# Two masked evictions moved behind the join of the inverse and the attention outputs on VectorE

### What is the reference?

```python
def step(S, inp):
    r_t, w_t, k_t, v_t, a_t, b_t = inp
    sa = jnp.einsum('bhij,bhj->bhi', S, a_t)
    S = S * w_t[:, :, None, :] + sa[..., None] * b_t[:, :, None, :] + v_t[..., None] * k_t[:, :, None, :]
    y = jnp.einsum('bhij,bhj->bhi', S, r_t) if emit else None
    return S, y
```

### What does the change do?

The masking of "ak" and that of "rb" and "rk" become one function again, `take_keys`, called once for each job. For jobs 0 to 3 and 5 to 7 VectorE's instructions and their order stay as they are. For job 4 the two "ak" maskings, which stood ahead of `join(0)` and `take_outputs()`, now stand behind them, and the wait of VectorE for its own emptying of oT 1 goes.

```diff
@@ -2095,14 +2095,12 @@
-            def mask_tokens(n):
+            def take_keys(n):
+                side = "up" if n % 2 == 0 else "lo"
                 if n:
                     vec.wait_ge(*when_full(("akv", n - 1)))
                 for g in range(2):
-                    masked(key_m[:, 4 * g:4 * g + 4], ("ak", n, g), ("up", "lo")[n % 2] + "_strict")
-
-            def mask_reads(n):
-                side = ("up", "lo")[n % 2]
+                    masked(key_m[:, 4 * g:4 * g + 4], ("ak", n, g), side + "_strict")
                 if n >= 4:
                     for g in range(2):
                         masked(out_keys(n)[:, 4 * g:4 * g + 4], ("rb", n, g), side + "_incl")
@@ -2243,7 +2241,7 @@
-            mask_tokens(0)
+            take_keys(0)
             scaled(1)
             turn_blocks(0)
             for t in range(4):
@@ -2251,7 +2249,7 @@
             for n in range(1, 4):
                 decayed(n + 1)
                 rates(n + 1)
-                mask_tokens(n)
+                take_keys(n)
                 scaled(n + 1)
                 turn_blocks(n)
                 if n == 1:
@@ -2385,12 +2383,10 @@
                 if n < 7:
                     decayed(n + 1)
                     rates(n + 1)
-                mask_tokens(n)
                 if n == 4:
                     join(0)
                     take_outputs()
-                    vec.wait_ge(*when_empty(("oT", 1)))
-                mask_reads(n)
+                take_keys(n)
                 if n < 7:
                     scaled(n + 1)
                     reads_scaled(n + 1)
```

### Where does the old version spend its time?

How to read it: one execution, slowest core, us unless ns; L and a number is a source line. 1 busy time by engine, 2 the same in 40 slices (tenths; PEclk the granted TensorE clock), 3 DMA queues, 4 the chain that set the end, 5 groups by cost and what they waited for, 6 DMA issues and landing times.

```text
span 1195.9 us, 15595 instructions
## 1 busy us (share of the span) xinstructions
PE 1131.4 (95%) x6191; PEld 787.1 (66%) x6191; DVE 645.7 (54%) x1360; ACT 337.4 (28%) x786; POOL 112.4 (9%) x107
## 2 busy tenths in 40 slices
PE   4899999979878999999999999999999999999997
PEld 2444857657778686556478888644555488888543
DVE  3222315766997965798226666631698135665400
ACT  2212223765643224225121121200525112112100
POOL 0000101110120011161000000100360000000000
PEclk9799999998888989999999999999999999999999
DMA  9722342000003202742248443434432354454410
GB/s 356 271 71 78 121 141 76 1 1 1 2 1 100 98 11 71 281 141 71 71 120 277 141 141 141 163 119 142 160 121 71 98 184 141 142 166 173 154 35 35
DMA packets 96666, 140.06 MB, mean 117 GB/s; under 512 B 12207, under 2 KB 63058, under 8 KB 96466
## 3 DMA queue, kind: packets, MB, share of 16 engines
q1 hardware_dynamic: 96228, 138.94, 34.2%
q10 hardware_dynamic: 366, 0.13, 0.0%
HBM read 138.01 MB, written 1.05 MB: 116 GB/s over the span
## 4 chain that ended last, share of the span: by engine, by line
PE 75%; DVE 17%; ACT 3%; DMA 2%; issue 2%; SPq 0%; POOL 0%; DVEq 0%; ACTq 0%
PE bank L1335 25%; PE bank L1354 13%; PE bank L825 12%; PE bank L480 2%; PE bank L473 2%; PE bank L1163 2%; DMA ring<-in_ada_w 2%; DVE work L2594 2%; DVE work L2589 1%; PE bank L1153 1%; PE bank L1044 1%; PE bank L1097 1%; PE bank L619 1%; DVE rot L2574 1%; DVE ring L2159 1%
## 5 line engine op out<-in xcount | busy, mean ns | idle before, releaser
L1335 PE MATMUL bank<-work,ring 128*128 128x256 f32 x1024 | 222.7, 379 | 0.0
L1335 PEld LDWEIGHTS bank<-work,ring 128*128 128x128 f32 x1024 | 194.2, 190 | 26.2
L825 PE MATMUL bank<-work,ring 128*128 128x256 f32 (+1 forms) x432 | 141.0, 485 | 2.4 <-ACT work L1405 2.4
L1354 PE MATMUL bank<-ring,work 128*128 128x512 f32 x288 | 124.2, 592 | 0.0
L825 PEld LDWEIGHTS bank<-work,ring 128*128 128x128 f32 x432 | 82.7, 194 | 56.0 <-issue 49.4
L1853 ACT ACTIVATE work<-work,prm 128x256 f32<-128x256 f32 x88 | 48.0, 593 | 250.5 <-DVE work L2734 224.0
L1354 PEld LDWEIGHTS bank<-ring,work 128*128 128x128 f32 x288 | 54.7, 190 | 68.0 <-issue 67.4
L2726 DVE TENSOR_TENSOR work<-bank,turned 128x512 f32<-128x512 f32 x44 | 30.4, 692 | 112.0 <-PE bank L1335 111.9
L1335 PE MATMUL bank<-work 128*128 128x256 f32 x384 | 83.9, 379 | 0.0
L1335 PEld LDWEIGHTS bank<-work 128*128 128x128 f32 x384 | 73.0, 190 | 9.9
L2744 DVE SCALAR_TENSOR_TENSOR work<-work,prm 128x256 f32<-128x256 f32 x176 | 77.1, 480 | 4.2 <-ACT work L1853 2.6
(11 more groups left out here) (454 smaller groups left out, 1759.7 us busy)
## 6 DMA issues: line engine op xcount, KB each, us to landing
ring<-in_w_up SPq DMA_DIRECT2D x32, 1024.0 KB, 7.7
ring<-in_w_in SPq DMA_DIRECT2D x24, 1024.0 KB, 7.7
ring<-in_w_down SPq DMA_DIRECT2D x16, 1024.0 KB, 6.0
ring<-in_ada_w SPq DMA_DIRECT2D x12, 1024.0 KB, 11.0
work<-in_w_up SPq DMA_DIRECT2D x12, 1024.0 KB, 7.7
ring<-in_w_out SPq DMA_DIRECT2D x10, 1024.0 KB, 6.2
work<-in_w_in SPq DMA_DIRECT2D x4, 1024.0 KB, 8.5
work<-in_w_down SPq DMA_DIRECT2D x4, 1024.0 KB, 6.0
```

The source lines that it names most:

```text
L825: ins = mm(b[0:rows, 0:toks], wt[:, k, off:off + rows], hT[:, k, 0:toks], start=(k == 0), stop=(k == KD - 1))
L1335: ins = mm(b[:, SEQ * half:SEQ * half + SEQ], wt[:, KD * half + k, P * j:P * j + P], xnT[:, k, :], start=(k == 0), stop=(k == KD - 1))
L1354: ins = mm(acc[2 * t + j][:, :], actT[:, k, P * t:P * t + P], wt[:, q, 512 * j:512 * j + 512], start=(k == 0), stop=(k == FB - 1))
```

### How long did it take before?

| | before |
|---|---|
| median of 3 executions | 1197.72 us (1195.99 to 1198.05) |
| the profiled execution's own time | 1197.72 us |
| its span in the trace | 1195.9 us |
| TensorE (PE) busy | 1131.4 us, 95% |
| VectorE (DVE) busy | 645.7 us, 54% |
| ScalarE (ACT) busy | 337.4 us, 28% |
| chain that ended last | PE 75%, DVE 17%, ACT 3%, DMA 2%, issue 2% |

### What was predicted before the run?

An alternation of TensorE and VectorE was taken to set the end, through job 4's L619 and the masking. Token loads 2.25 us later, less 0.33 us given back, made +1.9 us: 1199.6 us, range 1196.9 to 1201.7 us.

### What happened to the run time?

The kernel now needs 0.84% more time.

| | before | after |
|---|---|---|
| median of 5 executions each, taken together | 1198.05 us (1195.99 to 1198.62) | 1209.45 us (1202.99 to 1210.11) |
| ratio, with its 95% interval | | 1.0084 (1.0061 to 1.0105) |
| the profiled execution's own time; its span | 1197.72 us; 1195.9 us | 1204.26 us; 1202.3 us |
| its mean granted clock of TensorE | 0.972 | 0.968 |

So the change was slower by 11.4 us by these medians. Both kernels, executed again and again, spread over more than 10 us, and the five executions of before above lie near the bottom of its spread, as the experiments show.

The account below looks back on a forecast made before the run.

Parts of the forecast that it names:

- no change beyond 0.2%: The whole kernel's time staying within 0.2% of before, given a chance of 0.64; slower by more had 0.30.
- the mechanism and its place: In job 4, token loads (L609) wait for the "ak" masking and start at 323.9 instead of 321.65 us, 2.25 us later.
- the terms of the sum: On job 4's chain to L619: 2.25 us later token loads, less 0.33 us from a removed wait, making +1.9 us.
- The twelve token loads: TensorE's 12 loads for L609 take 1.92 us, as before, and end at about 325.8 us.
- a wait for a bank of the attention outputs: Ahead of L619, rb 1's wait for the bank of oT 0 is gone and gives back 0.33 us.
- the chain's delay: From L619 through VectorE's masking to about 352 us no slack was found, so delaying L619 delays the end: +1.9 us.
- The term for the clock: Further on, slack or TensorE's clock might absorb the added wait, helping reach about 1196.5 us; faster by over 0.2%: chance 0.06.

### Why was the prediction wrong, point by point?

The prediction was 1199.6 us (1196.9 to 1201.7), +1.9 us, and most likely no change beyond 0.2%. The first measurement was 1209.45 us, 11.4 us above before; all executions together make it 5.1 us, 0.42%, more than twice the forecast and just above the +4.0 us that the range allowed.

**The main cause.** The change lets VectorE empty two PSUM banks of job 4's keys only after the join and the attention outputs. TensorE's next transposes (the tokens) need these banks and stand idle for 1.7 to 2.3 us, job 4's read products come 2.5 us later, and TensorE spends more of the whole kernel at the low one of its two granted clocks (1.2 and 2.4 GHz). Over 95 executions of before and 60 of the changed kernel the mean time is 1202.4 and 1207.5 us, a difference of 5.1 us (plus or minus 1.0, 95%), and the mean granted clock, as a share of 2.4 GHz, is 0.9702 and 0.9656. In the two sets in which the kernels ran in turn on one chip the difference is 6.0 us (plus or minus 2.2) and 3.9 us (plus or minus 2.0). A clock of 0.9656 means 83 us of the span at 1.2 GHz ((1 - 0.9656) x 2 x the span), 0.9702 means 71.5 us. In a straight-line fit through all 218 executions of seven kernels, each with its own offset, one us more at the low clock costs 0.45 us, so these 11.5 us carry 5.2 us, and at equal clock the two kernels are 0.1 us apart (plus or minus 0.7). The fit doesn't part the wait from the low clock that comes with it; that more time at the low clock accompanies the whole loss is shown, that it would vanish without the low clock is not.

The page "TensorE: Matmul & The Clock Gate" of the Trainium skill, section "HAM oscillation — how this bites in real kernels", puts the penalty at half of the time spent at the low clock. The 0.45 measured here (plus or minus 0.03) is a little below that.

**Right: the mechanism and its place.** The prediction named the banks and the wait of the tokens for the key maskings. In three traces of the changed kernel the tokens wait 1.73 to 2.34 us, ended by the masking, and their loads start 1.50, 2.14 and 2.15 us later, counted from the start of job 4's corner matmuls, than before, where 2.25 us was forecast. With the tokens taken to other banks and VectorE's order kept, eight of the twelve didn't wait for VectorE; the ratio to before was 1.0008 (0.9976 to 1.0039), but by means the kernel was 2.5 us above before (plus or minus 2.7), which shows neither a loss nor that the loss was gone. From the corner matmuls to the read maskings the time was 6.9 and 7.5 us in two traces of before and 9.3, 10.4 and 9.5 us in three of after: +2.5 us, where +1.9 was forecast.

**Wrong: the terms of the sum.** The twelve token loads were taken at the 1.92 us of before, and the read products behind them at nothing more. Both depend on the clock. The twelve matmuls took 2.57 us and twice 2.82 us behind the gap, and 1.69 us with the gap filled by unused work; but in before they took 1.95 us in one trace and 2.73 us in the other, with no gap. From the first load of the read products to their masking it was 1.3 us in both traces of before, and 1.9, 2.1 and 1.2 us in the changed kernel. And 0.33 us was said to be given back because a wait for a bank of the attention outputs would be gone; the trace after still has 0.33 us of idle time ahead of the read products' loads, put down to nothing but issue, and the second trace of before has 0.29 us there although that bank had been emptied over 2 us earlier. That term was a reading of a coincidence in time.

**Wrong: that only the chain's delay counts.** The step that failed most was to take the delay of the chain for the whole cost, and TensorE's clock for something that could only absorb it. The term for the clock was put at nothing, and more time at the low clock goes with the whole 5.1 us. Of 95 executions of before 40 were under 1201 us, of the changed kernel's 60 none. A part of it falls over 100 us behind the change, in TensorE's work from the first matmul of line L811 to the first of L1163: 53.1 and 57.8 us in two traces of before, 56.4, 60.2 and 56.4 us in three of the changed kernel. So there before can be as slow as the changed kernel, and the 53.1 against 56.4 us of the first pair of traces is in part the little low clock that this one trace of before had there.

**Wrong: the base and its width.** The forecast added to 1197.72 us, the median of three executions within 2.1 us, and made the range 4.8 us wide. Before alone spreads from 1195.07 to 1209.66 us, and two traces of it have spans of 1195.9 and 1205.1 us. The mean of the first five executions of before was 1197.7 us, 4.7 us below its mean over 95; that of the first five after was 1208.2 us, 0.7 us above its own. Hence the measured 11.4 us (10.5 us by means) is 5.1 us of the change and some 5.4 us of which executions were drawn. Only 22 of 95 were under 1198.7 us, as all of the first five were, so executions taken together seem not to be independent; why is open, and it makes the plus or minus 1.0 above a lower bound. The changed kernel again, beside before, gave 1.0047 (1.0019 to 1.0075) and 1.0027 (1.0005 to 1.0049).

**Open.** Whether the additional time at the low clock comes from the gap itself or from the work coming later. The kernels side by side, with the mean time above that of before run in turn with each:

| kernel | tokens idle, in its traces | read masking behind the corner matmuls | mean above before |
|---|---|---|---|
| before | none | 6.9, 7.5 us | |
| before, four additions on VectorE ahead of the read maskings | none | 8.0, 7.2 us | 0.7 ± 2.9, 1.3 ± 1.9 us |
| changed, tokens in other banks | 1.26 us for four of twelve | 8.2 us | 2.5 ± 2.7 us |
| changed, gap filled with unused transposes | 0.21 us | 8.4 us | 3.0 ± 2.0 us |
| key maskings between join and outputs | 0.55 us | 8.8 us | 2.2 ± 2.0 us |
| changed, second and third trace | 1.73, 1.73 us | 10.4, 9.5 us | 6.0 ± 2.2, 3.9 ± 2.0 us |
| changed, 1.3 us more work on VectorE | 1.73 us | 10.4 us | 3.7 ± 3.1 us |

The loss tends to grow with the lateness, and filling the gap left 3.0 us of it, so the idle time by itself hardly explains the whole; but the intervals overlap, and nothing here decides. The edit meant to bring lateness without a gap moved the read maskings by only 0.4 us in the mean of two traces. Nor is the slow stretch far behind the change tied to the gap: from L811 to L1163 it was 56.5 us with the gap filled, and only 53.0 us with 1.3 us more work on VectorE, where the tokens waited 1.73 us.

### What carries over to other kernels?

Before moving an eviction behind other work, find who takes its PSUM bank next, and not only who reads its result: in the trace before, the masked keys were next read 5.8 us after the masking ended (at 327.67 us), but TensorE wrote into the first of the two banks from 321.86 us, just as the masking ended. Where a chain alternates between TensorE and another engine, price a new gap with the matmuls behind it at the low clock too, and look at the spread of the kernel's own executions with their granted clock before a change under 1% is forecast or believed; three that agree within 2 us may all lie at one end of a spread of 15 us.

### What did the runs show of the hardware?

The same program differs by 9.2 us between two traces, with a mean granted clock of 0.972 and 0.967, and on one chip 35 executions of it ranged from 1195.07 to 1209.51 us. The page "TensorE: Matmul & The Clock Gate" of the Trainium skill, section "What's actually happening", says that the number of slow matmuls at the start of one kernel varies from run to run; here the placing of the low clock also varies hundreds of us behind the start (0.91 and 0.83 from 440 to 500 us in two traces of before).

What an us at the low clock costs differs by stretch. From the first matmul of L811 to the first of L1163, where TensorE is busy 92% of the time in the first trace of before, eleven traces have about 10.6 to 27.7 us at the low clock and take 53.0 to 60.2 us, 0.43 us more for each us of it. From job 4's read maskings to L811, where it is busy 88% of the time, the same traces have 16 to 23 us at the low clock and take 112.8 to 117.2 us, with no relation between the two.

The clock fell without any wait of TensorE as well: in the first trace of before it was 1.00 from 438 to 442 us and 0.57, 0.50 and 0.50 in the next three stretches of 2 us, while TensorE was busy for 5.94 of these 6 us, mostly with products of 64x64 (L811 and L777).
